# Output projection of a hybrid decoder layer: which engine makes the low parts of the weight tiles

**Profile.** One profiled execution on the slowest core, in us unless ns is written; L12 is line 12 of the kernel. 1 busy time (PEld: TensorE's weight loads), 2 busy tenths in 40 slices (PEclk: granted clock), 3 DMA queues, 4 the chain that ended last, 5 costly groups with the idle time before them and its releaser, 6 DMA issues.

```text
span 3059.0 us, 56085 instructions
## 1 busy us (share of the span) xinstructions
PE 2879.2 (94%) x22957; PEld 2745.1 (90%) x22957; DVE 2333.5 (76%) x3649; ACT 1379.6 (45%) x2380; POOL 298.2 (10%) x296
## 2 busy tenths in 40 slices
PE   8999999989988878989989999999999999999995
PEld 8999999978876668879979999999999999999995
DVE  6757777866586656765678888888888888888898
ACT  5434555546455524432245444444444444434342
POOL 0020000024351211103420000000000000000000
PEclk9999999999999979999999999999999999999998
DMA  7664434468443853335344443443443455434333
GB/s 215 190 191 120 114 105 132 114 217 267 178 166 119 321 138 84 94 99 152 83 144 123 118 136 112 123 136 116 128 133 105 132 176 189 139 128 142 118 120 114
DMA packets 519317, 438.52 MB, mean 143 GB/s; under 512 B 35672, under 2 KB 476175, under 8 KB 512315
## 3 DMA queue, kind: packets, MB, share of 16 engines
q1 hardware_dynamic: 454742, 299.83, 34.1%
q0 software_dynamic: 20048, 82.12, 7.3%
q10 hardware_dynamic: 44272, 52.98, 5.1%
HBM read 376.66 MB, written 66.55 MB: 145 GB/s over the span
## 4 chain that ended last, share of the span: by engine, by line
PE 48%; DVE 6%; issue 1%; ACT 1%; DMA 0%; DVEq 0%; ACTq 0%
PE i L3082 41%; PE i L133 6%; DVE f_half L3565 1%; DVE x_blocks L3603 1%; PE i L3070 1%; DVE y_rows L3685 0%; DVE y_rows L3690 0%; DVE h_rows L3598 0%; DVE resid L3450 0%; DVE resid L3453 0%; DVE w_ring L3554 0%; DVE x_blocks L3471 0%; PE i L3091 0%; DVE f_sum L3558 0%; DVE ln_parts L3609 0%
## 5 line engine op out<-in xcount | busy, mean ns | idle before, releaser
L3082 PE MATMUL i<-x_blocks,f_half 128*128 128x272 f32 x10752 | 1362.6, 289 | 23.4 <-DVE h_rows L3598 9.6
L3082 PEld LDWEIGHTS i<-x_blocks,f_half 128*128 128x128 f32 x10752 | 1353.2, 189 | 28.5 <-DVE x_blocks L3603 12.3
L561 PE MATMUL a<-xb_in,w_half 128*128 128x272 f32 x4200 | 545.1, 291 | 8.9 <-DVE w_half L965 5.0
L561 PEld LDWEIGHTS a<-xb_in,w_half 128*128 128x128 f32 x4200 | 534.4, 189 | 17.9 <-issue 7.2
L3299 ACT CAST f_half<-w_ring 128x1024 fp32r<-128x1024 f32 (+2 forms) x370 | 346.2, 936 | 406.5 <-PE i L3082 351.7
L3565 DVE TENSOR_TENSOR f_half<-w_ring,f_half 128x1024 fp32r<-128x1024 f32 (+2 forms) x362 | 392.7, 1085 | 80.8 <-ACT f_half L3299 78.3
L3565 DVE TENSOR_TENSOR f_half<-f_sum,f_half 128x1024 fp32r<-128x1024 f32 (+2 forms) x148 | 159.4, 1077 | 81.8 <-ACT f_half L3299 81.8
L965 DVE TENSOR_TENSOR w_half<-w_ring,w_half 128x1024 fp32r<-128x1024 f32 x129 | 157.4, 1222 | 80.1 <-ACT w_half L699 79.8
L3299 ACT CAST f_half<-f_sum 128x1024 fp32r<-128x1024 f32 (+2 forms) x148 | 138.8, 938 | 153.1 <-PE i L3082 153.1
L699 ACT CAST w_half<-w_ring 128x1024 fp32r<-128x1024 f32 x125 | 131.3, 1050 | 110.3 <-PE a L561 105.6
L3055 POOL TENSOR_TENSOR f_half<-w_ring,f_half 128x512 fp32r<-128x512 f32 x8 | 12.4, 1555 | 1411.8 <-ACT f_half L3299 1411.8
(11 more groups left out here) (540 smaller groups left out, 4385.9 us busy)
## 6 DMA issues: line engine op xcount, KB each, us to landing
w_ring<-in_ffn_w_up_dram SPq DMA_DIRECT2D x88, 1024.0 KB
w_ring<-in_w_in_dram SPq DMA_DIRECT2D x52, 1024.0 KB, 8.8
w_ring<-in_ffn_w_down_dram SPq DMA_DIRECT2D x24, 1536.0 KB, 6.9
w_ring<-in_w_o_dram SPq DMA_DIRECT2D x16, 1024.0 KB
x_blocks<-s_blk ACTq DMA_DIRECT2D x17, 816.0 KB, 6.1
s_proj<-st ACTq DMA_DIRECT2D x48, 272.0 KB, 3.0
s_blk<-x_sums ACTq DMA_DIRECT2D x22, 544.0 KB, 7.0
kv_ring<-in_cmp_w_dram SPq DMA_DIRECT2D x16, 512.0 KB, 7.0
```

Source lines behind the costliest of these rows:

```text
L561: last = nc.tensor.matmul(ps[bank][:, 0:HT2], half(q, w)[:, k], XB[v[j]][:, k], start=j in (0, 1, 3) and k == 0 and i == 0, stop=k == HK - ...
L3082: last = nc.tensor.matmul(ps[bank][:, 0:HT2], half(e, j, wl_)[:, s], XB[:, x0 + s, xl_, BLK_OF[j]], start=start and s == 0 and i == 0, sto ...
```

**Old kernel.**

- median of 3 runs: 3057.41 us (3053.59 to 3057.72)
- profiled execution: 3061.03 us, span 3059.0 us
- TensorE matmuls busy: 2879.2 us (94%)
- VectorE, ScalarE, GpSimd busy: 2333.5, 1379.6, 298.2 us
- output projection's matmuls (L133): x1536, started from 1363.1 to 1559.1 us
- TensorE, 1406 to 1547 us: busy 141.00 of 141.00 us, granted clock 1.00
- VectorE, 1406 to 1547 us: busy 81.76 of 141.00 us
- GpSimd's low parts (L3042): x16, median 4717 and 4721 ns; the last at 1561.45, 4.51 us
- next matmuls behind the layer norm (L3070): from 1575.34 us, after 12.16 us without one

**Computes.**

```python
mixed = jnp.concatenate([o_nsa.astype(x.dtype), o_gdn.astype(x.dtype)], axis=-1) @ w_o   # 2048 x 2048
h = layer_norm(DN_ALPHA * x + mixed, ln1_g, ln1_b)
f, fbuf = conv_ffn(h, ffn_buf, ffn_w_up, ffn_conv_w, ffn_w_down)
```

**Modification.** VectorE makes the low parts of tiles 2 to 16, each behind the eviction and the shift of tile `n = t - 2`. GpSimd makes that of tile 17 alone. Nothing else is changed.

```diff
@@ gpsimd
-                for t in range(2, NO + 2):
-                    low(t)
+                gp.wait_ge(wl, NO + 1)
+                low(NO + 1)
@@ vector
                     dve.wait_ge(ev, n + 1)
                     nc.vector.tensor_tensor(x, x, SHIFT, ALU.subtract).then_inc(xc, 1)
+                    if n + 2 <= NO:
+                        t = n + 2
+                        dve.wait_ge(wh, t + 1)
+                        nc.vector.tensor_tensor(whole(t)[:, 1], RW4[:, t % 4], whole(t)[:, 0].bitcast(F32), ALU.subtract).then_inc(wl, 1)
                     if n == NO - 1:
                         break
```

**Forecast.** The prediction took TensorE to bound the output projection, its sixteen tiles following each other at about 12 us each. It added one 4.3 us stall ahead of tile 2 to 3057.4, giving about 3061.8 us, range 3057 to 3066.

**After the run.** Run time stayed within half a per cent, up by 0.20%.

The changed kernel took 3062.14 us (median of 11 runs), the kernel before 3056.9 us (11 runs). The medians lie 5.2 us apart (0.17%). The ratio over all runs, which is not the quotient of the medians, is 1.0020 with a 95% interval of 1.0013 to 1.0028: slower by 4.0 to 8.6 us. Single executions of either kernel spread over about 10 us, so the two profiled ones (spans 3056.5 us after, 3059.0 us before) can't be set side by side as a whole: ahead of tile 1, in work that the change doesn't touch, they already differ by 8 us (1369.9 and 1377.9). Stretches of them can.

What follows compares the result with a forecast made beforehand.

Steps and rivals of the forecast that it cites:

- Nothing to gain in the steady part: Output projection's steady tiles: a shorter subtraction gains nothing, as the low part is needed a whole tile later on either engine.
- some 2.3 us more work for VectorE in each tile: Output projection's steady tiles of about 12 us: VectorE has room for some 2.3 us more in each.
- The stall ahead of tile 2: Ahead of tile 2: TensorE starts near 1395.0 rather than 1390.66, a new stall of 4.3 us, once, never given back.
- The clock: After tile 2's gap of about 4 us: granted clock may fall to half level, costing 2.7 us; less likely than not.
- the likeliest case: Whole kernel: tile 2's stall of 4.3 us without a clock fall, about 3061.8 us.
- The sum: Whole kernel: 3057.4 + 4.3 is about 3061.8 us, range 3057 to 3066.
- the case that it held for less likely: Tile 2's gap also drops the clock: 4.3 + 2.7 = 7.0 us, making the kernel 3064.4 us.
- within 0.2%: Whole kernel: time stays within 0.2% of the kernel before, chance 0.70.
- slower: Whole kernel: slower by over 0.2% than the kernel before, chance 0.25.

**Why the prediction was right, and where a term was off.**

The main cause: on VectorE, which works in program order, tile 2's low part stood behind the wait for the column means (sums over tile 0 that TensorE makes only behind tile 1). TensorE stood still once for 3.84 us and then ran tile 2's first part at the half-level clock. In the profiled executions tile 3 began 6.8 us later after tile 1 than before the change, 4.1 us of it by tile 2's late start and 2.7 us by the clock. With that one low part issued ahead of the wait, still on VectorE, the kernel took 3055.58 us (ratio 0.9998, 0.9990 to 1.0007), against 3062.14 us with the change (1.0020, 1.0013 to 1.0028).

- **Nothing to gain in the steady part: right.** The forecast said that a faster subtraction (2.295 us on VectorE, 4.7 us on GpSimd) wins nothing, since TensorE wants the low part a whole tile later. From tile 3 to the layer norm the projection took 156.3 us before and 156.0 us after. The margin was less than a tile of 12 us, but enough: tile 4's low part was done 5.1 us ahead of its first matmul on GpSimd (1409.84 and 1414.90) and 7.5 us ahead on VectorE (1406.16 and 1413.66). The forecast also reckoned with some 2.3 us more work for VectorE in each tile; instead its busy time over this stretch fell from 91.4 to 66.0 us, for a reason that the last section gives.
- **The stall ahead of tile 2: right in cause and in size.** Forecast was a chain of means' matmuls, shift copies, subtraction and low part that makes tile 2 start 4.3 us later. The trace has the same chain. Tile 2 began 4.92 us after the means' matmuls began, against 0.72 us before the change (1389.94 to 1390.66): 4.2 us later. TensorE stood for 3.84 us of that; the rest is that the means' matmuls and tile 2 overlapped before. With TensorE kept busy through the gap by 28 more matmuls, tile 3 began 4.1 us late.
- **The clock: the term that the likeliest case put at nothing.** The forecast had seen the clock fall about 4 us after TensorE stopped for the layer norm, held a fall in a gap of about 4 us for less likely than not, and priced it at 2.7 us if it came. It came in both profiled kernels in which TensorE stood for 3.84 us, 3.1 and 3.4 us after the last matmul's end. In the changed kernel TensorE then ran 6.1 us at half level and tile 2 took 14.8 us; with the gap filled the granted clock stayed at 1.00 and tile 2 took 12.1 us, so the clock cost 2.7 us, the price that was forecast. With only tile 2's low part moved it was 2.9 us at half level and 13.4 us, a cost of 1.3 us. Why the same stall had two prices isn't shown.
- **The sum: near, in part by luck.** 3061.8 us was forecast and 3062.14 us measured. But the forecast's likeliest case, a stall without the clock, isn't what the traces show: their 6.8 us is the case that it held for less likely, at 7.0 us. Both 4.3 and 7.0 us lie within the measured 4.0 to 8.6 us, so the time can't tell the two cases apart. The forecast also started from a median of 3057.4 us, and in the comparison the kernel before took 3056.9 us, so the medians lie 5.2 us apart. A ratio of 1.0020 is also why "within 0.2%" and "slower" lay so close; the interval reaches to both sides of that bound.

The Trainium skill, "TensorE: Matmul & The Clock Gate", in Part 1 on the clock gate, says that the array's clock is at 1.2 GHz when it has been idle and at 2.4 GHz when it has been busy, and that the point of the switch differs between runs of one kernel. The traces agree with the two levels, 0.50 behind each stall and 1.00 with the gap filled. They hold no two runs of one kernel, but two kernels with the same stall of 3.84 us ran 6.1 us and 2.9 us at half level behind it.

**What to carry to other kernels.**

An operation that is moved to an engine working in order inherits every wait that stands before it there; look for the one iteration in which such a wait depends on the very engine that will consume the result. Moving off a slow engine wins nothing when its result was early anyway: here the subtraction became 2.4 us shorter, and the projection gained nothing. A short stall of TensorE may cost more than its length, since the half-level clock can follow it: here 3.84 us of standing made tile 3 later by 6.8 us in one execution and by 5.4 us in another.

**What the runs showed of the hardware.**

GpSimd's subtraction holds up VectorE. Before the change, VectorE's additions of 128x544 that came while GpSimd worked took over six times as long as in the kernel after. The instructions of that line, in the kernel before (count, min/median/max in ns), and one of them with the GpSimd subtraction beside it:

```profile
L3436 DVE TENSOR_TENSOR u_ext<-u_ext,u_conv x13: 4785/4790/4862, 1405.6 to 1550.0; 128x544 f32<-128x544 f32 x13
...
1405.12 4.72 POOL L3042 TENSOR_TENSOR o_w_a<-w_ring,o_w_a 128x2048 fp32r<-128x2048 f32 x1 [5.33 <-ACT o_w_a L3200]
1405.63 4.79 DVE L3436 TENSOR_TENSOR u_ext<-u_ext,u_conv 128x544 f32<-128x544 f32 x1 [0.25 <-ACT u_conv L3221]
```

And in the kernel after:

```profile
L3440 DVE TENSOR_TENSOR u_ext<-u_ext,u_conv x13: 718/719/720, 1406.7 to 1550.7; 128x544 f32<-128x544 f32 x13
```

Before the change, the addition at 1405.63 began 0.51 us into GpSimd's subtraction and ended 0.58 us after it. With only tile 2's low part on VectorE, a subtraction of VectorE that began 0.30 us into GpSimd's 4.58 us was 4.85 us long, and ended 0.57 us after GpSimd's. So the profile counts the waiting as busy time: VectorE's before held about 4.07 us of it in each of those thirteen, 53 us in all (13 x 4.07), and 4.0 us in one more addition at tile 1 (4675 ns before, 717 ns after). The fifteen moved subtractions of 2.295 us add 34 us. That makes 22.5 us of the 25.6 by which VectorE's busy time fell, though it was given more work; the rest isn't accounted for here. None of it lay on TensorE's path: from 1400 to 1550 us TensorE was busy for 150.00 of 150.00 us in both kernels.

The Trainium skill, "SBUF — State Buffer", in the section "SBUF: two separate sides", says that a VectorE operation with two inputs from SBUF and a GpSimd operation that reads SBUF exclude each other for a whole instruction. The traces agree for these additions, with 4790 ns beside GpSimd and 719 ns without it.
